# Borders of the expert stage: first weight tiles and first one-hot groups made ahead, gate banks swapped

**Trace summary.** How to read it: one execution, slowest core, us unless ns; L and a number is a source line. 1 busy time by engine, 2 the same in 40 slices (tenths; PEclk the granted TensorE clock), 3 DMA queues, 4 the chain that set the end, 5 groups by cost and what they waited for, 6 DMA issues and landing times.

```text
span 4447.4 us, 84244 instructions
## 1 busy us (share of the span) xinstructions
PE 4091.9 (92%) x30026; PEld 3701.5 (83%) x30026; DVE 3128.2 (70%) x5181; ACT 2393.5 (54%) x3981; POOL 95.8 (2%) x182
## 2 busy tenths in 40 slices
PE   5889997899998999789988999969999999987998
PEld 5889997777898999767777999957777799986777
DVE  6758857877565886787756678497776678768555
ACT  4146657544433665754445566484443466566444
POOL 0000000000000000000000000000000000000000
PEclk8999999999999999999989999999998999999999
DMA  7345551687513555258743455508883245532554
GB/s 266 111 128 175 180 179 57 198 283 250 164 50 121 175 175 180 75 171 284 258 146 114 157 177 178 169 24 283 284 282 125 88 159 176 179 117 66 190 192 146
DMA packets 203620, 748.59 MB, mean 168 GB/s; under 512 B 22704, under 2 KB 23856, under 8 KB 202192
## 3 DMA queue, kind: packets, MB, share of 16 engines
q1 hardware_dynamic: 178416, 646.51, 43.7%
q0 software_dynamic: 25056, 100.15, 7.5%
HBM read 745.52 MB, written 1.05 MB: 168 GB/s over the span
## 4 chain that ended last, share of the span: by engine, by line
PE 81%; DVE 11%; issue 4%; ACT 3%; DMA 1%; DVEq 0%; ACTq 0%; SPq 0%
PE ps L1842 14%; PE ps L1843 14%; PE ps L1844 14%; PE ps L2260 11%; PE ps L2262 11%; PE ps L2261 11%; DVE t_lo L1705 3%; PE ps L1961 2%; DVE oh L1710 2%; DVE t_lo L1041 1%; DVE arena L1716 1%; ACT t_hi L612 1%; PE ps L1874 1%; PE ps L2213 1%; PE ps L1858 1%
## 5 line engine op out<-in xcount | busy, mean ns | idle before, releaser
L1041 DVE TENSOR_TENSOR t_lo<-raw,t_hi 128x1024 fp32r<-128x1024 f32 x1180 | 1444.6, 1225 | 1095.9 <-ACT t_hi L612 1072.8
L612 ACT CAST t_hi<-raw 128x1024 fp32r<-128x1024 f32 x1180 | 1237.6, 1050 | 1565.7 <-PE ps L1844 805.1
L1842 PE MATMUL ps<-h_hi,t_hi 128*128 128x256 f32 x5344 | 1548.0, 290 | 73.7 <-DVE h_lo L1182 33.8
L1843 PE MATMUL ps<-h_lo,t_hi 128*128 128x256 f32 x5344 | 1525.1, 285 | 0.0
L1844 PE MATMUL ps<-h_hi,t_lo 128*128 128x256 f32 x5344 | 1524.0, 285 | 0.0
L1842 PEld LDWEIGHTS ps<-h_hi,t_hi 128*128 128x128 f32 x5344 | 1036.8, 194 | 99.9 <-issue 73.3
L1843 PEld LDWEIGHTS ps<-h_lo,t_hi 128*128 128x128 f32 x5344 | 1039.4, 195 | 0.8 <-issue 0.5
L1844 PEld LDWEIGHTS ps<-h_hi,t_lo 128*128 128x128 f32 x5344 | 1038.3, 194 | 0.0
L2260 PE MATMUL ps<-t_hi,h_hi 128*128 128x512 f32 x2048 | 815.1, 398 | 16.3 <-DVE t_lo L1041 16.0
L2262 PE MATMUL ps<-t_hi,h_lo 128*128 128x512 f32 x2048 | 802.4, 392 | 0.0
L2261 PE MATMUL ps<-t_lo,h_hi 128*128 128x512 f32 x2048 | 801.0, 391 | 0.0
(11 more groups left out here) (275 smaller groups left out, 2873.8 us busy)
## 6 DMA issues: line engine op xcount, KB each, us to landing
raw<-u_tiles SPq DMA_DIRECT2D x512, 512.0 KB, 3.3
raw<-v_tiles SPq DMA_DIRECT2D x512, 512.0 KB, 4.2
raw<-w_tiles SPq DMA_DIRECT2D x188, 512.0 KB, 3.7
oh<-w_tiles POOLq DMA_DIRECT2D x160, 512.0 KB, 4.8
arena<-w_tiles SPq DMA_DIRECT2D x16, 512.0 KB, 3.7
arena<-keys_t POOLq DMA_DIRECT2D x4, 1024.0 KB, 5.0
arena<-mla_w POOLq DMA_DIRECT2D x1, 4096.0 KB, 14.0
arena<-lora POOLq DMA_DIRECT2D x2, 1280.0 KB, 8.5
```

Source lines behind the costliest of these rows:

```text
L612: act.copy(t_hi[:, j % SPL, :], raw[:, j % RAW, :]).then_inc(hi_done, 1)
L1041: tts(t_lo[:, j % SPL, :], raw[:, j % RAW, :], t_hi[:, j % SPL, :].bitcast(F32), ALU.subtract).then_inc(lo_done, 1)
L1842: mm(o, hi[:, c, :], h_hi[:, c, :], start=(c == 0), stop=False)
L1843: mm(o, hi[:, c, :], h_lo[:, c, :], start=False, stop=False)
```

**Timings so far.**

| | before |
|---|---|
| median of 3 runs | 4443.0 us |
| profiled execution, its own time | 4449.47 us |
| its span | 4447.4 us |
| TensorE granted clock, mean | 0.973 |
| PE busy | 4091.9 us (92%) |
| DVE busy | 3128.2 us (70%) |
| ACT busy | 2393.5 us (54%) |
| chain that ended last | PE 81%, DVE 11%, issue 4%, ACT 3%, DMA 1% |
| DMA | 748.59 MB, mean 168 GB/s |

**Reference program.**

```python
def peer(h, w_q, sub_keys, u_tab, v_tab):          # 256 tokens, 8 heads, top 16 of 128 x 128 experts
    q = (h @ w_q).reshape(B, S, PEER_HEADS, 2, PEER_HALF_2)
    s = jnp.einsum('bshpd,hpnd->bshpn', q, sub_keys).astype(jnp.float32)
    v1, i1 = lax.top_k(s[..., 0, :], PEER_TOPK)
    v2, i2 = lax.top_k(s[..., 1, :], PEER_TOPK)
    cand = (v1[..., :, None] + v2[..., None, :]).reshape(B, S, PEER_HEADS, PEER_TOPK * PEER_TOPK)
    cv, ci = lax.top_k(cand, PEER_TOPK)
    e1 = jnp.take_along_axis(i1, ci // PEER_TOPK, axis=-1)
    e2 = jnp.take_along_axis(i2, ci % PEER_TOPK, axis=-1)
    idx = e1 * N_KEYS + e2
    g = jax.nn.softmax(cv, axis=-1).astype(h.dtype)
    def experts(args):
        hc, ic, gc = args
        act = jax.nn.gelu(jnp.einsum('bcd,bchkd->bchk', hc, u_tab[ic]), approximate=False)
        return jnp.einsum('bchk,bchkd->bcd', gc * act, v_tab[ic])
    ...
```

**Change tried.**

- q to u: ScalarE casts the first two u tiles during the last two q tiles; TensorE no longer waits for the last four score copies before it starts on u (they use other banks).
- u to gates: the columns of the first two groups are made before the last u tiles end, the rows as soon as their `t_lo` buffer is free; ScalarE makes its columns of the first group between its last two gelus. The rows' buffer of a group is chosen by the parity of the tile numbers. The first group of a pass goes to banks 6 and 7, so TensorE multiplies it before the last u result is taken from bank 1.
- gates to v: ScalarE casts the first v tile during the gate pass and VectorE subtracts it before the last group's gates; ScalarE prepares the second activation slice before it casts the second v tile.

```diff
--- before.py
+++ after.py
@@ -136,7 +136,7 @@
 HSPLIT = {"ffn0": 3, "ffn1": 6, "ffn2": 9, "ffn3": 13, "wo": 11}
 
 EB = 4
-GATE_BANKS = [0, 6]
+GATE_BANKS = [6, 0]
 LRU_BANKS = [2, 4, 6, 2]
 POOL_BANKS = [6, 7, 2, 3]
 
@@ -370,7 +370,10 @@
                      R=chunks_of(rk["R"], k), V=chunks_of(rk["rw"][:, 8:12, :], k))
 
         wa_hi, wa_lo = h_hi, h_lo
-        hot_rows = [t_lo[:, b, :].rearrange("p (q k) -> p q k", q=8) for b in range(2)]
+        def hot_rows(l, b):
+
+            return t_lo[:, (SEGS[f"u{l}"][0] + b) % SPL, :].rearrange("p (q k) -> p q k", q=8)
+
         hot_cols = [v[:, :, :, :].rearrange("p a q k -> p (a q) k") for v in (oh1, oh2)]
 
         def pair_bank(bank):
@@ -621,7 +624,7 @@
                 first, count = SEGS[name][:2]
                 tiles_in_loops(act, first + 2, count - 2, lambda n, j, k, i: upper(n, j, i, name))
 
-            def project(name, take_out):
+            def project(name, take_out, then=None):
 
                 first, count = SEGS[name][:2]
 
@@ -632,6 +635,8 @@
                 for k in (count - 2, count - 1):
                     act.wait_ge(tile_used, first + k + 1)
                     take_out(k, (first + k) % 2).then_inc(taken, 1)
+                    if then:
+                        upper(first + k + 2, first + k + 2, None, then)
 
             def at(k):
                 return bass.ds(k, 1) if not isinstance(k, int) else slice(k, k + 1)
@@ -928,7 +933,7 @@
                     a = 0 if which.startswith("mix") else 24
                     modulate(mods[:, a:a + 8])
 
-            def odd_hots(l):
+            def odd_hots(l, last_two):
 
                 away = acc[:, :].rearrange("p (b q k) -> p b q k", b=2, q=4)
                 n = T // 8
@@ -952,13 +957,17 @@
                     ins.then_inc(weighted, 1)
 
                 distances(0)
-                for m in range(n):
+                last_two(KEYS - 2)
+                weights(0)
+                last_two(KEYS - 1)
+                distances(1)
+                for m in range(1, n):
                     if m + 1 < n:
                         distances(m + 1)
                     weights(m)
 
             def peer(l):
-                project(f"q{l}", lambda k, b: act.copy(tk["q"][:, at(k), :], ps[:, b:b + 1, 0:T]))
+                project(f"q{l}", lambda k, b: act.copy(tk["q"][:, at(k), :], ps[:, b:b + 1, 0:T]), f"u{l}")
                 for tt in range(TT):
                     for b in range(4):
                         seen(score_mm)
@@ -973,8 +982,6 @@
                 def step(n, j, k, i):
                     upper(n, j, i, name)
                     gelu(j - first - 2, i, j % 2)
-                upper(first, first, None, name)
-                upper(first + 1, first + 1, None, name)
                 a = 2
                 for tt in range(TT):
                     b = STEPS * tt + SOFT + 3
@@ -987,12 +994,16 @@
                 in_loops(act, name, SC_SLOT + 2, TK_SLOT + 2, step)
                 act.wait_ge(sel_ready, TT * (l + 1))
                 in_loops(act, name, TK_SLOT + 2, KEYS, step)
-                for k in (KEYS - 2, KEYS - 1):
+
+                def last_two(k):
+
                     act.wait_ge(tile_used, first + k + 1)
                     gelu(k, None, (first + k) % 2)
-                odd_hots(l)
+
+                odd_hots(l, last_two)
                 name = f"v{l}"
                 first = SEGS[name][0]
+                upper(first, first, None, name)
                 act.wait_ge(gated, (T // 8) * (l + 1))
 
                 def upper_gated(k, i, j):
@@ -1002,7 +1013,8 @@
                     upper(n, j, i, name)
                     upper_gated(j - first + 1, i, j + 1)
                 upper_gated(0, None, first)
-                tiles_in_loops(act, first, KEYS - 1, step)
+                upper_gated(1, None, first + 1)
+                tiles_in_loops(act, first + 1, KEYS - 2, step)
                 upper(first + KEYS - 1, first + KEYS - 1, None, name)
                 act.wait_ge(tile_used, first + KEYS)
                 for tt in range(TT):
@@ -1699,16 +1711,26 @@
 
             def gates(l):
 
-                def hots(m, b):
+                first, n = SEGS[f"u{l}"][0], T // 8
+
+                def rows(m, b):
 
                     cols = bass.ds(m * 8, 8) if not isinstance(m, int) else slice(8 * m, 8 * m + 8)
-                    tts(hot_rows[b], iota.unsqueeze(1).broadcast_to([P, 8, P]),
-                        sel[:, 0, cols].unsqueeze(2).broadcast_to([P, 8, P]), ALU.is_equal)
+                    return tts(hot_rows(l, b), iota.unsqueeze(1).broadcast_to([P, 8, P]),
+                               sel[:, 0, cols].unsqueeze(2).broadcast_to([P, 8, P]), ALU.is_equal)
+
+                def columns(m, b):
+
                     for q in range(4):
                         col = lambda w: sel[:, w, bass.ds(m * 8 + q, 1)] if not isinstance(m, int) \
                             else sel[:, w, 8 * m + q:8 * m + q + 1]
                         ins = ts(hot_cols[b][:, q, :], iota, col(1), col(2), ALU.is_equal, ALU.mult)
-                    ins.then_inc(hot, 1)
+                    return ins
+
+                def hots(m, b):
+
+                    rows(m, b)
+                    columns(m, b).then_inc(hot, 1)
 
                 def gate(m, b):
                     two = bass.ds(m * 2, 2) if not isinstance(m, int) else slice(2 * m, 2 * m + 2)
@@ -1717,19 +1739,23 @@
                                view, ALU.mult).then_inc(gated, 1)
 
                 dve.wait_ge(sel_ready, TT * (l + 1))
+                columns(0, 0)
+                columns(1, 1)
+                dve.wait_ge(tile_used, first + KEYS - 1)
+                rows(0, 0).then_inc(hot, 1)
+                dve.wait_ge(tile_used, first + KEYS)
+                rows(1, 1).then_inc(hot, 1)
                 dve.wait_ge(taken, TAKEN[f"u{l}"] + KEYS)
-                n = T // 8
-                hots(0, 0)
+                seen(gates_t)
+                gate(0, 0)
                 with seen.loop(n // 2 - 1, {gates_t: 2}) as i:
-                    hots(i * 2 + 1, 1)
-                    seen(gates_t)
-                    gate(i * 2, 0)
                     hots(i * 2 + 2, 0)
                     seen(gates_t)
                     gate(i * 2 + 1, 1)
-                hots(n - 1, 1)
-                seen(gates_t)
-                gate(n - 2, 0)
+                    hots(i * 2 + 3, 1)
+                    seen(gates_t)
+                    gate(i * 2 + 2, 0)
+                lower(SEGS[f"v{l}"][0], SEGS[f"v{l}"][0], f"v{l}")
                 seen(gates_t)
                 gate(n - 1, 1)
 
@@ -1744,11 +1770,13 @@
                         ALU.subtract).then_inc(wal, 1)
 
                 def step(n, j, k, i):
-                    lower(n, j, name)
+                    if j > first:
+                        lower(n, j, name)
                     lower_gated(k + 1, j - first + 1, i, j + 1)
                 lower_gated(0, 0, None, first)
                 if l == 3:
-                    tiles_in_loops(dve, first, KEYS - 1, step)
+                    step(first, first, 0, None)
+                    tiles_in_loops(dve, first + 1, KEYS - 2, lambda n, j, k, i: step(n, j, k + 1, i))
                 else:
                     groups = ADA[l + 1][1] // 8
 
@@ -2213,7 +2241,7 @@
                             ins = mm(ps[:, 2 + b, k * P:(k + 1) * P], tk["q"][:, hp, tt * P:(tt + 1) * P],
                                      tk["keys"][:, hp, :], start=True, stop=True)
                         ins.then_inc(score_mm, 1)
-                seen(score_out, 4)
+                seen.skip(score_out, 4)
                 marks = [(STEPS * tt + CHOSEN + 2, tt) for tt in range(TT)]
                 a = 0
                 for b, k in marks:
@@ -2225,19 +2253,18 @@
                     ins.then_inc(chosen_t, 1)
                 products(f"u{l}", a)
 
-                pe.wait_ge(taken, TAKEN[f"u{l}"] + KEYS)
-
                 def gate(b):
 
                     for half, made in enumerate((hot, weighted)):
                         seen(made)
                         o = ps[:, GATE_BANKS[b] + half, :].rearrange("p (e t) -> p e t", t=4)
                         for q in range(4):
-                            ins = mm(o[:, :, q], hot_rows[b][:, 4 * half + q, :].bitcast(F32),
+                            ins = mm(o[:, :, q], hot_rows(l, b)[:, 4 * half + q, :].bitcast(F32),
                                      hot_cols[b][:, 4 * half + q, :], start=True, stop=True)
                     ins.then_inc(gates_t, 1)
 
                 gate(0)
+                pe.wait_ge(taken, TAKEN[f"u{l}"] + KEYS)
                 gate(1)
                 with seen.loop(T // 16 - 1, {hot: 2, weighted: 2, gated: 2}):
                     for b in range(2):
```

**Predicted.** TensorE, busy 92% of the span, was taken as the bound, with VectorE pacing the gate pass. Gains of 4 x (4.7 + 3.6) + 3.6 = 37 us, less 3 for overlaps, gave 4409 us, range 4398 to 4425.

**Outcome.** The edit hardly moved the run time (-0.46%).

The changed kernel takes 4429.6 us (median of 6 runs, 4419.4 to 4433.5) against 4445.5 us for the kernel before (6 runs beside it): the ratio is 0.9954, 95% interval 0.9942 to 0.9966. By this ratio the gain is 0.46%, or 20 us (15 to 26), where 37 were counted and 34 forecast; the two medians lie 15.9 us apart. The profiled execution took 4430.9 us, its span is 4428.8.

The account below looks back on a forecast made before the run.

Parts of the forecast that it names:

- the q border: Scores to first expert half: TensorE's 2.96 us idle goes and the clock stays near full, another 1.8 us; 4.7 us a layer.
- the gate pass: First expert half to one-hot gate pass: two groups stand ready, first gate multiply at about 703.5; 3.6 us a layer gained.
- the v border: Gate pass to second expert half: first tile's cast and subtraction move ahead; 0.7 us in layers 0 to 2, 1.5 in layer 3.
- The strongest way to a slower kernel: Interleaved first groups throw ScalarE and VectorE out of step: 128 groups cost 0.35 us more each, 45 us, 4451 us; no chance given.

**Why the forecast was too large.**

The forecast was 4409 us, 34 us less, from three borders: 18.8 us from q to u (the q border), 14.4 from u to the gates (the gate pass), 3.6 from the gates to v (the v border), less 3 for overlaps. The measured gain is 20 us (15 to 26).

**The main cause of the outcome.** Two borders gave what was counted; the third turned into a loss, because in layers 0 to 2 VectorE subtracts the second v tile only behind an instruction that waits for a transfer (the adaLN fold, a piece of work for the next layer), and TensorE, which now comes earlier, stood still there for 4.79, 3.11 and 4.37 us. In two profiles of each kernel the q border gave 19.8 and 17.2 us, the gate pass 14.2 both times, and the v border cost 8.7 and 4.0, where 3.6 were to be gained. The borders together gave 25 and 27 us of the 37 counted; the v border alone is short by 12.3 and 7.6. With only the v part of the change put back the v stages of layers 0 to 2 became 8.7 us shorter than in the changed kernel. With the v part kept and the first two folds of each v stage moved behind later subtractions, the pauses were gone, the v stages of all four layers took 9.0 us less than in the kernel before, and the kernel took 4411.3 us, ratio 0.9916 (0.9899 to 0.9933) against 0.9954 (0.9942 to 0.9966) for the change. That this time is close to the forecast of 4409 is partly luck: the v border gave 9.0 us there, not 3.6.

**The q border: right.** The argument was that a pause of 2.96 us costs another 1.8 us, since the tiles behind it run at half the clock. Without the pause the clock column stays at 1.00, and this part of the change alone shortened the four stretches by 19.8 us, 5.0 a layer, more than the pauses of 11.8 us in all. (By whole times that kernel gained 14 us, 8 to 20, which fits this and also a gain of the pauses alone.) One detail is not fixed: in one of eight stretches of the kernel before, the clock stayed up behind the pause, and it cost only 3.2 us.

**The gate pass: right.** In layer 0 the first gates start 1.9 us after the last u product instead of 6.2, and the pass ends 3.8 us earlier after it; VectorE sets the pace of the pass before and after. ScalarE's new order costs it a wait at the second group only, 0.25 to 0.61 us, and once in layer 1 another 0.37, not in each group. The strongest way to a slower kernel, every group dearer by 0.35 us, didn't come about.

**The v border: the step that failed.** The forecast said that the second tile's low half queues behind the adaLN fold, and counted 0.7 us of gain in each of layers 0 to 2, 2.1 in all. These layers lost 10.0 us in the first pair of profiles and 5.9 in the second. The queue was named rightly, but it was priced as if it could only eat up a part of the gain. Three things that the change moves were left out:

- The first v product came 1.7 us sooner after the gate pass (2.33 us of wait instead of 4.00). Behind the shorter wait the first tile ran at the full clock in five of the eight layers profiled, 2.7 us for twelve products, where the kernel before ran its first six at half the clock. In layer 0 TensorE was back for the second tile 4.0 us after the gate pass instead of 7.0, but the fold's weights are requested only when the gate pass ends, whatever TensorE does. That alone makes a pause of 2.2 to 2.4 us: so long it was in a run that kept the next v tile's load back until the second subtraction was done.
- The early subtraction of the first v tile sets its buffer free, and a 512 KB load starts 0.95 us before the gate pass ends, beside the fold's transfer. That transfer then took 4.5 to 6.4 us instead of 3.7 to 4.0, and with the load kept back 3.8 to 4.0 again. This brought the pause to as much as 4.8 us. The Trainium skill, page "DMA: Bandwidth & Descriptors", section "Issuing engines are not separate DMA queues", says that DMAs started by the scalar, sync or gpsimd engine "will ultimately run on the same 16 DMA engines and interleave with each other". These numbers agree: GpSimd's transfer took longer with SyncE's load beside it.
- The clock was low behind the pause. The tile behind a pause of 4.79 us took 5.1 us for the twelve products that take 2.7 at the full clock, so the low clock, which had cost the first tile 1.3 us (4.3 us instead of 3.0 from its first product to its last), now cost the second one 2.4.

Layer 3 has no folds, and there the v border gained 1.4 and 1.9 us, near the 1.5 forecast. So the term came out near its size where no fold stood in VectorE's queue, and had the wrong sign in the three layers where one did. With the folds moved these three gained 7.7 us, 2.6 each: more than the 1.7 us by which the first product comes sooner, since there the first tile ran at the full clock as well, which the forecast put at nothing.

**What is chance.** The stages that the change doesn't touch differ by 4 to 8 us between two profiles of one kernel: 1059.4 and 1067.4 us before, 1066.1 and 1061.9 after. The attention layer's mixing stage took 223.5 us at a mean granted clock of 0.92 and 234.6 at 0.88 in two executions of the same program. The Trainium skill, page "TensorE: Matmul & The Clock Gate", section "What's actually happening", says of the start of a kernel that its count of matmuls at the low clock differs from run to run of the same kernel. The two profiles show such a difference in the middle of one. Two spans alone would have given 18.6 or 32.9 us for this change. The median difference of 15.9 us and the 25 us of the borders in the first pair lie within the interval of 15 to 26 us, the 27 of the second pair just above it. So the v border accounts for the miss at the borders, but for 1.6 us of the q border in the second pair; what the whole time lacks beyond that isn't settled.

**What to carry to other kernels.**

When an engine with a fixed instruction order is made to arrive earlier, look at the next instruction in that order which waits for a transfer, and ask when that transfer is requested and not only how long it waited so far: in layer 0 a wait of 1.08 us became one of 5.43. Buffers freed early start loads early, and these compete with the one transfer that the border hangs on. Compare stage by stage, with two profiles of the same kernel beside it, before a few microseconds are put down to a change.

**What the runs showed of the hardware.**

- Pauses of TensorE around 2.2 to 3 us may or may not be followed by the low clock, so their length alone doesn't decide it. Behind a wait of 2.33 or 2.34 us at the end of the gate pass the twelve products of the first v tile ran at a granted clock of 1.00 in 11 of 16 cases (four runs, four layers) and at a mean of 0.63 to 0.65 in the other five; behind 4.00 us they ran at a mean of 0.50 to 0.67 in all 16. Behind the 2.96 us pause ahead of u the clock was low in 7 of 8 stretches. Behind pauses of 2.24 to 2.43 us that followed the first v tile the second tile ran at a mean of 0.63 to 0.65 in four of four. One of these, where the next 5.7 us ran at a mean of 0.70:

```profile
809.30:815.00 5.70, 5.70 (x18) 4.55 (x19) 2.81 (x4) 1.13 (x2) 0.53 (x1) 0.70 0.91 259
```

- With a 512 KB load of SyncE's issued 1.25 us ahead of it, a 512 KB transfer of GpSimd's took 4.50 to 6.35 us from issue to landing in the changed kernel; with that load kept back it took 3.79 to 3.98, up to 2.4 us less.
- Between two executions of one program, one stage of 230 us varied by 11 us with the granted clock (mean 0.92 and 0.88, TensorE busy 201.7 and 212.9 us), while DVE and ACT busy times were equal to 0.2 us.
